# Four gate pieces of the weight stream summed in steps 7 to 10 of the attention, in place of steps 11 to 14

## The edit

Only the places of the four gate pieces in the stream and the steps of their sums change.

```diff
-GATE_AFTER = {("gm", 3): 0, ("pm", 2): 1, ("pm", 3): 2, ("mm", 0): 3}
-GATE_STEPS = (11, 12, 13, 14)
+GATE_AFTER = {("mp", 0): 0, ("pm", 1): 1, ("gm", 2): 2, ("mp", 1): 3}
+GATE_STEPS = (7, 8, 9, 10)
```

## The computation

```
shift, scale, gate = split(silu(c) @ ada_w + ada_b, 3)
h = rms_norm(x) * (1 + scale) + shift
u, g_pool, q_a, kv_a, g_mla, m_pool, m_mla = split(h @ w_in)
A = multi-scale pooling(u);  B = attention(q_a, kv_a), 16 heads, 1280 keys
y = (sigmoid(m_pool) * ((A * silu(g_pool)) @ w_proj_pool)
     + sigmoid(m_mla) * ((B * silu(g_mla)) @ w_proj_mla)) @ w_out
out = rms_norm(x + gate * y)
```

## Baseline

| | |
|---|---|
| Time, median of 3 runs (lowest, highest) | 347.11 us (346.83, 347.36) |
| The profiled execution: its time, span of its slowest core | 347.52 us, 345.8 us |
| Busy in the span: TensorE, VectorE, ScalarE, GpSimd | 313.7, 225.4, 192.6, 146.4 us |
| Mean granted TensorE clock of that core | 0.956 |
| Loads of `wraw` from the stream | 58 of 1024 KB, median 6.8 us from issue to landing |
| Start of the row maximum of steps 7 to 11 | 209.13, 219.00, 232.03, 242.69, 255.57 us |
| Start of the row maximum of steps 12 to 15 | 263.55, 273.74, 284.71, 297.45 us |

### Its profile

The page is one execution under the profiler, slowest core; times in us unless marked ns, Lnnn a source line. Parts: engine busy times, 40 slices in busy tenths (PEclk is TensorE's granted clock), DMA queues, the critical chain, the costliest instruction groups (busy, mean ns, idle before and its releaser), DMA issues.

```text
span 345.8 us, 5033 instructions; the slowest of 8 cores (340.5 to 345.8 us)
## 1 busy us (share of the span) xinstructions
PE 313.7 (91%) x1964; PEld 270.4 (78%) x1964; DVE 225.4 (65%) x330; ACT 192.6 (56%) x269; POOL 146.4 (42%) x106
## 2 busy tenths in 40 slices
PE   7379899999969999999999999999999799899692
PEld 6149878889848878789888898898888789687492
DVE  0135888848996936965654657555369569774975
ACT  3127775927359837465747656746363733846523
POOL 1000300564605655853255415513541687089900
PEclk9656999999989999999999999999999989999998
DMA  7999799960829479864662773655634969282901
GB/s 209 326 325 310 230 279 322 290 245 1 293 76 268 156 260 311 295 207 148 175 250 92 245 211 127 208 214 176 213 128 133 344 201 272 118 258 116 354 4 61
DMA packets 11768, 73.04 MB, mean 211 GB/s; under 512 B 1568, under 2 KB 1696, under 8 KB 3552
## 3 DMA queue, kind: packets, MB, share of 16 engines
q1 hardware_dynamic: 11600, 72.18, 63.8%
q0 software_dynamic: 144, 0.52, 0.7%
HBM read 72.18 MB, written 0.52 MB: 210 GB/s over the span
## 4 chain that ended last, share of the span: by engine, by line
PE 67%; DVE 14%; DMA 10%; ACT 3%; issue 3%; POOL 2%; SPq 1%; DVEq 0%; ACTq 0%
DMA wraw<-in_xk 8%; PE psW L260 8%; PE psW L262 7%; PE psW L261 7%; PE psT L1349 7%; PE psW L1419 4%; DVE wlo L580 3%; PE psS L1598 2%; PE psS L1597 2%; PE psS L1596 2%; PE psS L1599 2%; PE psS L1595 2%; DMA wraw<-in_stream 2%; PE psO L262 2%; PE psO L261 2%
## 5 line engine op out<-in xcount | busy, mean ns | idle before, releaser
L580 POOL TENSOR_TENSOR wlo<-wraw,whi 128x512 fp32r<-128x512 f32 x96 | 137.2, 1461 | 129.8 <-ACT whi L676 129.8
L676 ACT ACTIVATE whi<-wraw 128x2048 fp32r<-128x2048 f32 x41 | 78.3, 1915 | 10.2 <-DMA wraw<-in_stream 9.4
L580 DVE TENSOR_TENSOR wlo<-wraw,whi 128x2048 fp32r<-128x2048 f32 x17 | 41.6, 2450 | 19.3 <-ACT whi L676 19.3
L933 DVE TENSOR_TENSOR ptL<-psT,ptH 128x512 fp32r<-128x512 f32 (+1 forms) x48 | 27.2, 593 | 22.9 <-ACT ptH L676 22.9
L260 PE MATMUL psW<-whi,hTH 128*128 128x512 f32 (+1 forms) x88 | 35.4, 403 | 3.1 <-POOL wlo L580 1.9
L676 ACT ACTIVATE ptH<-psT 128x512 fp32r<-128x512 f32 (+1 forms) x48 | 23.5, 525 | 23.5 <-PE psT L1349 23.5
L262 PE MATMUL psW<-whi,hTL 128*128 128x512 f32 (+1 forms) x88 | 34.0, 387 | 0.0
L261 PE MATMUL psW<-wlo,hTH 128*128 128x512 f32 (+1 forms) x88 | 34.0, 386 | 0.0
L1180 DVE TENSOR_REDUCE nmax<-psS 128x1 f32<-128x1280 f32 x16 | 23.8, 1488 | 13.1 <-PE psS L1599 13.1
L829 ACT ACTIVATE E<-psS,nmax 128x1280 f32<-128x1280 f32 x16 | 21.3, 1331 | 12.2 <-DVE nmax L1180 12.1
L1349 PE MATMUL psT<-ident,E 128*128 128x128 f32 x160 | 23.1, 276 | 1.5 <-DVE ptL L933 1.5
(11 more groups left out here) (246 smaller groups left out, 753.2 us busy)
## 6 DMA issues: line engine op xcount, KB each, us to landing
wraw<-in_stream SPq DMA_DIRECT2D x58, 1024.0 KB, 6.8
wraw<-in_xk SPq DMA_DIRECT2D x5, 1024.0 KB, 16.3
row<-in_rows SPq DMA_DIRECT2D x6, 256.0 KB, 8.6
wv<-in_wv SPq DMA_DIRECT2D x1, 1024.0 KB, 11.3
wkv<-in_wkv SPq DMA_DIRECT2D x1, 768.0 KB, 11.3
win<-in_win POOLq DMA_DIRECT2D x1, 512.0 KB, 6.6
gate<-in_gate_b SPq DMA_DIRECT2D x1, 512.0 KB, 10.7
xo<-in_xk SPq DMA_DIRECT2D x1, 512.0 KB, 7.0
```

Source lines behind the costliest of these rows:

```text
L580: last = engine.tensor_tensor(lo(p)[:, cols], raw(p)[:, cols], hi(p)[:, cols].bitcast(F32), ALU.subtract)
L676: return nc.scalar.activation(out, x, ACT.Copy, scale=scale)
L933: return tt(out, x, h.bitcast(F32), ALU.subtract)
```

## Timing with the edit

Run time went up by 8.1%.

The changed kernel takes 377.25 us, median of four runs (375.80 to 377.69), beside 347.24 us (346.83 to 349.52) for the kernel before: a ratio of 1.081, 95% interval 1.076 to 1.087. The profiled execution took 377.65 us with a span of 375.9 us on its slowest core.

What follows compares the result with a forecast made beforehand. TensorE was taken to set the pace around the change, with VectorE's waits for loads added in steps 7 to 9. 347 + 25 - 5 - 5 plus some 3 us gave 365 us; predicted 366 us, range 357 to 374.

Steps and rivals of the forecast that it cites:

- The piece behind each gate piece: Steps 7 to 9: VectorE splits the piece five places behind directly after the sum that frees it, standing still through its load.
- The forecast of 11 us more in step 7: End of step 7: the next row maximum comes at about 230 instead of 219.00, 11 us late.
- By the same terms steps 8 and 9 last about 18 and 20 us: Steps 8 and 9: about 18 and 20 us instead of 13.0 and 10.7, so 5 and 9 us more.
- The same terms: Step 7's chain, reused for steps 8 and 9: sums, load 7.3, high part 1.9, split 2.3, evacuation 0.7, turned weights 1.3 us.
- Some loads will start on an idle queue: Loads of the weight stream: some land sooner than 7.3 us, by 1 to 2 us each; 5 us taken off.
- The end: Steps 13 and 14: the hold-up by step 11's sum and the sum in step 14 go, 5 us less for both.
- The matmuls at the lower granted clock after the waits: TensorE's matmuls following the waits: slower at the lower granted clock, some 3 us more.
- The strongest way to the other side: Steps 7 to 9: loads and splits still finish within the matmuls, only the end's 5 us show: 342 us; faster given 0.03.

## Looking back

### Why the direction was right and the size too small

The main cause of the 30 us: each gate piece takes one of the five buffers of the ring, and the piece five places behind it is loaded only when VectorE has summed it. The change puts the sums of steps 7, 8 and 9 right ahead of VectorE's split of exactly that piece. VectorE works in order, so it stands still while the piece is loaded and ScalarE makes its high part: 8.78, 8.06 and 8.58 us on the slowest core, where these splits waited 0.69, 2.96 and 2.24 us before. TensorE waits behind it, 10.12, 5.64 and 11.75 us at the ends of the three steps. With the sums one step earlier in the same stream the splits came without these waits and the kernel took 355.5 and 357.4 us; with the sums in place and the gate pieces one unit later in the stream it took 352.6 us (the kernel before, on that chip: 348.6 to 350.2). With the time of the sums about halved (seven of their eight products cut to 64 of 1024 columns) the three steps still took about 18, 18 and 22 us, so VectorE time is not the main cause; and with only the first two sums earlier, step 9 still took 21 to 25 us.

Point by point:

- The piece behind each gate piece, and VectorE's wait for it in steps 7 to 9: right. The forecast of 11 us more in step 7 met 10.45 us.
- The step that failed is the length of the two steps behind it, "By the same terms steps 8 and 9 last about 18 and 20 us", which is 5 and 9 us more; they took 20.59 and 24.08 us, 7.56 and 13.42 us more. It put a wait at nothing. The next weight piece stands in the queue behind the released one and the next gate piece, and ScalarE makes its high part ahead of the last turned weights, so the next sum, and with it the next release, starts late: by 2.66 us in step 8 and 2.52 us in step 9. With ScalarE's two high parts moved behind the exponent the ratio fell from 1.081 to 1.057, some 8.5 us: about these 5.2 us and the 3.4 us by which the two sums became shorter, as GpSimd's split no longer ran beside them.
- The same terms took the sums as 3.3 us each; they lasted 3.5, 4.05 and 4.56 us, 2.2 us more over the three. Sums in the kernel before had taken from 2.6 to 4.0 us.
- "Some loads will start on an idle queue and land sooner than 7.3 us, by 1 to 2 us each; I take off 5 us": too much for the core that counts. From the end of the sum to the start of the high part it took 6.8, 6.1 and 6.6 us on the slowest core, together 2.4 us less than three times 7.3 us. On the four cores with the short waits (6.7 to 6.9 us before each split) it was some 7 us less; but the time is that of the slowest core.
- The 5.2, 2.2 and 2.6 us make 10 us, against the 11 us between the forecast of 366 us and 377.25 us. The rest is small terms of either sign, among them the 1.56 us by which step 7 starts later.
- The end: 5 us less in steps 13 and 14 was forecast, 5.5 us measured on the slowest core. Part of this is that core's own: in the kernel before half of the cores spent 7.6 to 7.7 us in step 13, not 11.0.
- The matmuls at the lower granted clock after the waits were put at 3 us. What shows on the path is step 10, 1.7 us longer at a mean granted clock of 0.90; in steps 8 and 9 the slower matmuls lie beside VectorE's wait, and the chain that ended last holds none of them.
- The strongest way to the other side, loads and splits hidden by the matmuls, did not come about: TensorE waited 10.12 us for VectorE at the end of step 7.

Not settled: with the waits before the splits removed by taking the sums one step earlier, the kernel still took 2.0% more (1.4 to 2.7) than the kernel before. Its trace shows, on one core, TensorE idle for 2.3 us in step 7 and 3.8 us in step 9, while sums and splits are lengthened beside GpSimd, and TensorE busy throughout steps 8 and 10 at a granted clock of 0.88 and 0.93, 1.5 and 1.25 us longer than at 1.00 in the kernel before. The DMA engines are busy throughout its step 8. How much each takes wasn't separated by a run, nor why half of the cores wait longer for their loads.

### What to carry to other kernels

In a ring of buffers that is filled in order, moving one use moves the load of another piece: write down, for each piece, which use releases it and when it is needed, before and after the move. If an engine that works in order releases a piece and needs it next, it waits for the whole load; one step of distance took away some 23 of the 30 us here. Then look at what queues behind the released piece, and which engine takes that before more urgent work. And read the loads on the slowest core, not on one core taken at random: here the same wait was 6.8 us on half of the cores and 8 to 9 us on the others.

### What was not expected of the hardware

A VectorE product of 128x64 elements, a sixteenth of the width of a gate product, took 1.19 us while GpSimd was splitting a piece, and 0.28 us on another core where GpSimd had just finished; two of them beside GpSimd took 2.06 to 2.59 us. Two of 128x1024 took 4.05 and 4.56 us beside GpSimd, and 2.59 us where GpSimd had not yet begun. The two engines' instructions seem to take turns, so that a short one costs a turn of its neighbour (GpSimd's 128x512 split took 1.26 us). The Trainium skill, "SBUF — State Buffer", section "SBUF: two separate sides", says that a VectorE instruction with two SBUF inputs and a GpSimd instruction that reads SBUF share a pair of ports, which the one that starts first holds for its whole instruction while the other blocks. The 1.19 us for 64 columns, near the length of one of GpSimd's instructions, agrees with that.
